# The end of a two-block layer stack summed with tokens on partitions, routing reordered, and zero products placed in TensorE's pauses

## The edit

Four groups of 512-column zero products (keep_busy) stand in TensorE's program: 12 before the constants land, 20 after the input is turned, 8 and 6 in routing. In routing the selection starts from the logits without the squares' sums, TensorE sums the squares itself in 16 small products, VectorE builds the first pick matrix before the rows' low parts, the rows become ready in two halves, the second half is gathered into other PSUM banks, and the gates are worked out after the first gather; there the final gain is also laid out over all partitions. The last expert's result isn't brought back to xt: xt is turned into four PSUM banks with tokens on partitions during the last expert, products with pick_t and the expert's result in two halves are added there, squares, root and scaling are taken from those banks, and the store follows. The wait of all engines for the squares' sums ahead of the branch is gone; GpSimd alone waits there, for the first gather.

```diff
+LAST_BANK = ((3, 6), (7, 2))
+
+
+def keep_busy(k, pe, bank, n):
+
+    for _ in range(n):
+        clear_banks(k, pe, [bank])
...
     pe.wait_ge(sem["zero_set"], 1)
+    keep_busy(k, pe, 7, 12)
     pe.wait_ge(sem["consts_landed"], 16)
...
         mm.then_inc(sem["x_turned"], 1)
+    keep_busy(k, pe, 7, 20)
...
     mm.then_inc(sem["logits_ready"], 1)
-    pe.wait_ge(sem["x_added"], 20)
-    tensor_norm_rows(k, pe, FFN1, 7, k.sq[:, 0, :])
-    for t in range(TT):
-        for half in range(2):
+    for half in range(2):
+        for t in range(TT):
             for c in range(4):
                 mm = pe.transpose(ps[:, 2 * t + half, c * P:(c + 1) * P], k.h32[:, 4 * half + c, t * P:(t + 1) * P], k.const("ident"))
             mm.then_inc(sem["rows_turned"], 1)
+    pe.wait_ge(sem["x_added"], 20)
+    for b in range(4):
+        pe.wait_ge(sem["squared"], SQUARED[FFN1] + b + 1)
+        for c in (2 * b, 2 * b + 1):
+            for t in range(TT):
+                mm = pe.matmul(ps[:, 6 + t, 0:1], k.sq[:, c, t * P:(t + 1) * P], k.const("ones", 1), start=c == 0, stop=c == KD - 1)
+    mm.then_inc(sem["rows_total"], 1)
     chosen = k.routing["chosen"]
     pe.wait_ge(sem["chosen"], 1)
     pe.wait_ge(sem["tables_landed"], 16)
+    pe.wait_ge(sem["rows_root"], 4)
     pe.matmul(ps[:, 6, 0:NE], k.table("before"), chosen[:, 0, :], start=True, stop=True)
     pe.matmul(ps[:, 6, NE:2 * NE], k.const("ones"), chosen[:, 0, :], start=True, stop=False)
     pe.matmul(ps[:, 6, NE:2 * NE], k.table("before"), chosen[:, 1, :], start=False, stop=True)
     pe.matmul(ps[:, 6, 2 * NE:3 * NE], k.const("ones"), chosen[:, 0, :], start=True, stop=False)
     pe.matmul(ps[:, 6, 2 * NE:3 * NE], k.const("ones"), chosen[:, 1, :], start=False, stop=True).then_inc(sem["counted"], 1)
-
-
-def tensor_gather(k, pe, half):
-
-    for f in range(4 * half, 4 * half + 4):
-        out = k.ps[:, 6 + f % 4 // 2, f % 2 * S:(f % 2 + 1) * S]
-        n = 0
+    for c in range(KD):
+        mm = pe.matmul(ps[:, 4 + c // 4, c % 4 * P:(c % 4 + 1) * P], k.param("final2", c).to_broadcast([P, P]), k.const("ident"),
+                       start=True, stop=True)
+    mm.then_inc(sem["gain_turned"], 1)
+    keep_busy(k, pe, 7, 8)
...
+def tensor_gather(k, pe, n):
+
+    for f in range(4 * (n % 2), 4 * (n % 2) + 4):
+        out = k.ps[:, gather_bank(n) + f % 4 // 2, f % 2 * S:(f % 2 + 1) * S]
         for t in range(TT):
-            for part in (k.rows_hi, k.rows_lo):
-                mm = pe.matmul(out, part[:, t, f * P:(f + 1) * P], k.pick[:, t, :], start=n == 0, stop=n == 3)
-                n += 1
+            pe.matmul(out, k.rows_hi[:, t, f * P:(f + 1) * P], k.pick[:, t, :], start=t == 0, stop=False)
+            mm = pe.matmul(out, k.rows_lo[:, t, f * P:(f + 1) * P], k.pick[:, t, :], start=False, stop=t == TT - 1)
     mm.then_inc(k.sem["gathered"], 1)
...
     for half in range(2):
+        pe.wait_ge(k.sem["xg_lo"], e // 2 * 2 + half + 1)
         hi, lo = tensor_slab(k, pe)
...
+    for n, c in ((0, 0), (0, 1), (1, 0), (1, 1)):
+        out, w = k.ps[:, 4 + n, :], slice(n * 512, (n + 1) * 512)
+        pe.matmul(out, a_hi[:, 2 * half + c, :], hi[:, c, w], start=first and c == 0, stop=False, skip_group_check=True)
+        pe.matmul(out, a_hi[:, 2 * half + c, :], lo[:, c, w], start=False, stop=False, skip_group_check=True)
+        mm = pe.matmul(out, a_lo[:, 2 * half + c, :], hi[:, c, w], start=False, stop=False, skip_group_check=True)
+        if last and n == 0 and c == 1:
+            mm.then_inc(k.sem["half_down"], 1)
     mm.then_inc(k.sem["slab_used"], 1)
+
+
+def tensor_turn_sums(k, pe, where):
+
+    t, half = where
+    for c in range(4):
+        pe.matmul(k.ps[:, LAST_BANK[t][half], c * P:(c + 1) * P], k.xt[:, 4 * half + c, t * P:(t + 1) * P], k.const("ident"),
+                  start=c == 0, stop=False, skip_group_check=True)
...
-    pe.wait_ge(sem["rows_ready"], 1)
     for half in range(2):
-        if run or half:
+        if run:
             pe.wait_ge(sem["xg_lo"], 2 * run * pairs + half)
-        tensor_gather(k, pe, half)
-    pe.wait_ge(sem["xg_lo"], 2 * run * pairs + 2)
+        else:
+            pe.wait_ge(sem["rows_ready"], half + 1)
+        tensor_gather(k, pe, run * NE + half)
+    if run == 0:
+        keep_busy(k, pe, 1, 6)
...
+            if last and f in (4, 5, 6):
+                tensor_turn_sums(k, pe, ((0, 0), (0, 1), (1, 0))[f - 4])
             tensor_down(k, pe, 1, 0)
...
-        for half in range(2):
-            tensor_down(k, pe, half, 1)
-        if e % 2 and e < run * NE + NE - 1:
-            pe.wait_ge(sem["xg_lo"], e + 3)
-    pe.wait_ge(sem["ye_lo"], run * NE + NE)
-    tensor_give_back(k, pe, NE)
+        tensor_down(k, pe, 0, 1)
+        if last:
+            tensor_turn_sums(k, pe, (1, 1))
+        tensor_down(k, pe, 1, 1, last=last)
 
 
 def tensor_finish(k, pe):
 
     sem = k.sem
-    tensor_norm_rows(k, pe, FINAL2, 4, k.sq[:, 0, :])
-    for t in range(TT):
-        for half in range(2):
-            pe.wait_ge(sem["h_whole"], 4 * WHOLE[FINAL2] + 2 * half + 2)
-            for c in range(4):
-                mm = pe.transpose(k.ps[:, 2 * t + half, c * P:(c + 1) * P], k.h32[:, 4 * half + c, t * P:(t + 1) * P], k.const("ident"))
-            mm.then_inc(sem["out_turned"], 1)
+    for half in range(2):
+        pe.wait_ge(sem["last_lo"], half + 1)
+        for t in range(TT):
+            out, c = k.ps[:, LAST_BANK[t][half], :], slice(half * 512, (half + 1) * 512)
+            pe.matmul(out, k.pick_t[:, t * P:(t + 1) * P], k.ye_hi[:, c], start=False, stop=False, skip_group_check=True)
+            pe.matmul(out, k.pick_t[:, t * P:(t + 1) * P], k.ye_lo[:, c], start=False, stop=False,
+                      skip_group_check=True).then_inc(sem["out_summed"], 1)
...
+    for half in range(2):
+        for t in range(TT):
+            act.activation(k.rows_hi[:, t, half * 4 * P:(half + 1) * 4 * P], k.ps[:, 2 * t + half, :], ACT.Copy,
+                           scale=k.root[:, t:t + 1]).then_inc(sem["rows_hi"], 1)
+
+
+def scalar_gates(k, act):
+
+    sem, col = k.sem, k.route_columns
     act.wait_ge(sem["top_two"], 1)
     act.activation(col[:, 8:10], col[:, 6:8], ACT.Exp).then_inc(sem["route_exp"], 1)
+    act.wait_ge(sem["gain_turned"], 1)
+    act.activation(k.last_gain[:, :], banks(k, 4, 2), ACT.Copy).then_inc(sem["gain_laid"], 1)
...
+    if run == 0:
+        scalar_gates(k, act)
...
-    scalar_root_rows(k, act, 5, k.ps[:, 4, 0:TT], k.eps)
-    act.wait_ge(sem["root_ready"], 5)
-    for t in range(TT):
-        act.wait_ge(sem["out_turned"], 2 * t + 1)
-        act.activation(k.out_rows[:, t, 0:4 * P], k.ps[:, 2 * t, :], ACT.Copy, scale=k.root[:, t:t + 1]).then_inc(sem["out_copied_scalar"], 1)
+    scalar_table(k, act, ACT.Sqrt)
+    act.wait_ge(sem["slot_gated"], NE)
+    for half in range(2):
+        if half == 0:
+            act.wait_ge(sem["half_down"], 1)
+        else:
+            act.wait_ge(sem["slab_used"], END)
+        c = slice(half * 512, (half + 1) * 512)
+        act.activation(k.ye_hi[:, c], k.ps[:, 4 + half, :], ACT.Copy, scale=k.slot_gate[:, :]).then_inc(sem["last_hi"], 1)
+    for n in range(4):
+        t, half = n % 2, n // 2
+        act.wait_ge(sem["out_summed"], n + 1)
+        last = act.activation(k.out_squares[:, n, :], k.ps[:, LAST_BANK[t][half], :], ACT.Square, accum_out=k.small[:, 2 * t + half:2 * t + half + 1])
+    last.then_inc(sem["out_squared"], 1)
+    act.wait_ge(sem["out_total"], 1)
+    act.activation(k.root[:, :], k.small[:, 4:6], ACT.Sqrt, scale=1.0 / D, bias=k.eps[:, :]).then_inc(sem["rows_root"], 1)
...
-    vector_squares(k, dve, FFN1)
     dve.wait_ge(sem["logits_ready"], 1)
     order.done(dve.tensor_copy(logit[:, :, :], ps[:, 4:6, 0:NE]))
-    vector_root_rows(k, dve, 4)
...
+    vector_root_rows(k, dve, 4)
     dve.wait_ge(sem["counted"], 1)
     order.done(dve.scalar_tensor_tensor(k.places[:, :, 0:NE], ps[:, 6, 0:2 * NE].rearrange("p (t e) -> p t e", t=TT),
                                         1.0, chosen[:, :, :], ALU.add, ALU.mult))
-    placed = order.n
     dve.tensor_reduce(k.total[:, 0:1], ps[:, 6, 2 * NE:3 * NE], AX.X, ALU.max)
-    low_rows(2)
-    order.wait(placed)
+    order.wait()
     order.done(dve.tensor_scalar(k.places[:, :, 0:NE], k.places[:, :, 0:NE], -1.0, None, ALU.add))
-    low_rows(3).then_inc(sem["rows_ready"], 1)
+    vector_pick(k, dve, 0, k.slots(0))
+    for half in range(2):
+        for t in range(TT):
+            c = slice(half * 4 * P, (half + 1) * 4 * P)
+            dve.wait_ge(sem["rows_hi"], 2 * half + t + 1)
+            last = dve.scalar_tensor_tensor(k.rows_lo[:, t, c], ps[:, 2 * t + half, :], k.root[:, t:t + 1],
+                                            k.rows_hi[:, t, c].bitcast(F32), ALU.mult, ALU.subtract)
+        last.then_inc(sem["rows_ready"], 1)
...
+    order.done(dve.tensor_tensor(col[:, 6:8], col[:, 2:4], col[:, 0:2], ALU.subtract))
+    order.wait()
```

(155 more changed lines are left out.)

## The computation

```python
def second_block(x, ...):
    ...
        hn = rms_norm(h, ffn_norm[i])
        ...
            h = h + moe_swiglu(hn, ...)
    return rms_norm(h, final_norm)

def moe_swiglu(h, w_router, w_gate, w_up, w_down):
    logits = (t @ w_router).astype(jnp.float32)
    top_val, top_idx = lax.top_k(logits, TOP_K)            # 2 of 8
    top_w = jax.nn.softmax(top_val, axis=-1)
    ...
    for e in range(N_EXPERTS):
        out = out + gates[:, e:e + 1] * swiglu(t, w_gate[e], w_up[e], w_down[e])

def rms_norm(x, g):
    y = xf * lax.rsqrt(jnp.mean(xf * xf, axis=-1, keepdims=True) + EPS)
    return y * g
```

## Baseline

| what | value |
|---|---|
| median of three executions | 1967.03 us (1960.39 to 1967.33) |
| the profiled execution, its own time | 1969.69 us |
| its span in the trace | 1968.4 us |
| mean granted TensorE clock | 0.982 |
| PE busy | 1914.6 us (97%) |
| DVE busy, ACT busy | 1446.8 us (74%), 1136.8 us (58%) |
| chain of work that ended last | PE 93%, DVE 3%, ACT 2%, issue 1% |
| one slab's high part on ACT (w_hi, line 1025) | 1916 ns |
| one slab's low part on DVE (w_lo, line 1428) | 2295 ns |

### Its profile

One profiled execution on the slowest core, in us unless ns is written; L12 is line 12 of the kernel. 1 busy time (PEld: TensorE's weight loads), 2 busy tenths in 40 slices (PEclk: granted clock), 3 DMA queues, 4 the chain that ended last, 5 costly groups with the idle time before them and its releaser, 6 DMA issues.

```text
span 1968.4 us, 27053 instructions
## 1 busy us (share of the span) xinstructions
PE 1914.6 (97%) x11714; PEld 1700.8 (86%) x11714; DVE 1446.8 (74%) x1151; ACT 1136.8 (58%) x904; POOL 23.8 (1%) x19
## 2 busy tenths in 40 slices
PE   7999999999998999999899999999999999999996
PEld 7999999999996999988788888888888888888885
DVE  5475867556656766543688889888898888988985
ACT  4364555435433444443577767777677767777774
POOL 0011100000000000000000000000000000000000
PEclk8989999999999999999899999999999999999998
DMA  9523565555552565551599999999999999999992
GB/s 301 172 86 129 172 209 193 187 178 172 193 180 78 169 194 177 188 171 65 184 367 359 355 327 359 363 372 354 334 350 367 354 358 343 337 373 365 357 368 82
DMA packets 261743, 503.91 MB, mean 256 GB/s; under 512 B 7744, under 2 KB 106176, under 8 KB 261616
## 3 DMA queue, kind: packets, MB, share of 16 engines
q1 hardware_dynamic: 260976, 499.41, 72.4%
q0 software_dynamic: 496, 2.56, 0.4%
q10 hardware_dynamic: 144, 0.12, 0.0%
HBM read 501.01 MB, written 1.05 MB: 255 GB/s over the span
## 4 chain that ended last, share of the span: by engine, by line
PE 93%; DVE 3%; ACT 2%; issue 1%; DMA 0%; SPq 0%; DVEq 0%; ACTq 0%
PE ps L445 12%; PE ps L447 11%; PE ps L446 11%; PE ps L894 11%; PE ps L895 10%; PE ps L896 10%; PE ps L917 5%; PE ps L916 5%; PE ps L918 5%; PE ps L480 1%; PE ps L904 1%; DVE w_lo L1428 1%; PE ps L881 1%; PE ps L750 1%; PE ps L749 1%
## 5 line engine op out<-in xcount | busy, mean ns | idle before, releaser
L1428 DVE TENSOR_TENSOR w_lo<-raw,w_hi 128x2048 fp32r<-128x2048 f32 x474 | 1086.2, 2295 | 375.9 <-ACT w_hi L1025 373.7
L1025 ACT ACTIVATE w_hi<-raw 128x2048 fp32r<-128x2048 f32 x474 | 907.7, 1916 | 553.7 <-PE ps L447 303.8
L445 PE MATMUL ps<-ht_hi,w_hi 128*128 128x256 f32 x1344 | 382.9, 285 | 0.0
L446 PE MATMUL ps<-ht_lo,w_hi 128*128 128x256 f32 x1344 | 381.8, 284 | 0.0
L447 PE MATMUL ps<-ht_hi,w_lo 128*128 128x256 f32 x1344 | 381.7, 284 | 0.0
L894 PE MATMUL ps<-w_hi,xg_hi 128*128 128x512 f32 x896 | 358.0, 400 | 2.9 <-DVE xg_lo L1961 2.4
L895 PE MATMUL ps<-w_lo,xg_hi 128*128 128x512 f32 x896 | 352.6, 394 | 0.0
L896 PE MATMUL ps<-w_hi,xg_lo 128*128 128x512 f32 x896 | 352.3, 393 | 0.0
L445 PEld LDWEIGHTS ps<-ht_hi,w_hi 128*128 128x128 f32 x1344 | 259.4, 193 | 1.0 <-issue 1.0
L446 PEld LDWEIGHTS ps<-ht_lo,w_hi 128*128 128x128 f32 x1344 | 259.3, 193 | 0.1
L447 PEld LDWEIGHTS ps<-ht_hi,w_lo 128*128 128x128 f32 x1344 | 259.3, 193 | 0.0
(11 more groups left out here) (345 smaller groups left out, 2109.9 us busy)
## 6 DMA issues: line engine op xcount, KB each, us to landing
raw<-in_moe_w_gate SPq DMA_DIRECT2D x112, 1024.0 KB, 6.5
raw<-in_moe_w_up SPq DMA_DIRECT2D x112, 1024.0 KB, 6.5
raw<-in_moe_w_down SPq DMA_DIRECT2D x112, 1024.0 KB, 6.2
raw<-in_w_in SPq DMA_DIRECT2D x28, 1024.0 KB, 5.5
raw<-in_ret_w_in SPq DMA_DIRECT2D x24, 1024.0 KB, 5.2
raw<-in_w_gate_up SPq DMA_DIRECT2D x22, 1024.0 KB, 5.1
raw<-in_w_down SPq DMA_DIRECT2D x11, 1024.0 KB, 4.8
raw<-in_dense_w_gate SPq DMA_DIRECT2D x11, 1024.0 KB, 5.3
```

The lines of the kernel that those rows point to most:

```text
L445: pe.matmul(out, w_hi, x_hi, start=start, stop=False, **kw)
L446: pe.matmul(out, w_hi, x_lo, start=False, stop=False, **kw)
L1025: act.activation(k.hi_slab(n), k.raw_slab(n), ACT.Copy).then_inc(k.sem["split_hi"], 1)
L1428: dve.tensor_tensor(k.lo_slab(n), k.raw_slab(n), k.hi_slab(n).bitcast(F32), ALU.subtract).then_inc(k.sem["split_lo"], 1)
```

## Expected

The prediction took TensorE to bound the kernel almost everywhere, so only three pauses in its chain could pay: 1967 - 2 (start) - 7 (routing) - 5 (end) = 1953 us. Range 1944 to 1962 us with 8 chances in 10.

## Timing with the edit

Faster: a run takes 0.61% less time than it did.

The changed kernel took 1951.9 us (median of six executions, 1949.95 to 1955.95); the kernel before, six executions too, 1963.25 us (1960.39 to 1967.33). The ratio is 0.9939, with a 95% interval of 0.9925 to 0.9954: about 12 us faster.

The account below looks back on a forecast made before the run.

Parts of the forecast that it names:

- The start: First slab's 48 products: zero products just ahead should leave TensorE at full speed there, about 2 us off.
- Routing: Last Fourier product to first expert product: expert start 9 to 10 us earlier, less some 4 us standing; net 7 off.
- The gather was to start about 2 us earlier: In routing: the selection no longer waits for the squares' sums, so the gather can start about 2 us earlier.
- the second half's conversion off the path: In routing, between gather and first expert product: the second half's conversion leaves the path; no size of its own.
- The forecast stand of 4 us for the third slab: In routing: ScalarE and VectorE do the gates before the third slab, so TensorE should stand some 4 us.
- The end: Last product to end of span, 25 us: about 18 us stays, turns add about 1.8 us; net 5 us off.
- TensorE's passage through the branch: At the end: 7.63 us that stays, because TensorE reaches the branch only after its last product.
- the sixteen turns of the sums during the last expert: During the last expert: the sixteen turns of xt add about 1.8 us.
- The forecast's way to no gain: Third slab starved to half clock, zero products delaying first features and gather, branch exposed in full: about 1964 us.

## Review

### Why the total came out as predicted, though its steps did not

The main cause of the 12 us, as far as the runs settle it, is twofold. About half is the end: before, TensorE stood 7.63 us in its passage through the branch after the last work ahead of it; after, 0.20 us of such standing is left there. With the old end put back and the rest kept, the kernel had a ratio of 0.9969 to the kernel before, the whole change 0.9939: the end gives 0.3%, some 6 us, give or take 4 by the two intervals. With the new end kept but all engines made to wait at the branch until the last product, the ratio was 0.9975: no gain of the new end is left that these intervals could show. The other half is the start and routing, 0.9969 with the old end. There either part of the change gives as much: routing's new order alone 0.9966, the zero products alone 0.9963.

The sum forecast was 2 us at the start, 7 in routing and 5 at the end: 14 off 1967, 1953 us. Measured were 1951.9 us and about 12 us off. The total held by luck: two steps erred in opposite directions. By the times alone, some 6 us each for the end and for start and routing, the forecast's 5 and 9 are hardly outside the intervals; it is the traces that show the steps wrong.

The start: 2 us were forecast from zero products ahead of the first slab's products. The 48 products took 5.75 us in place of 7.40 in the profile. The step held; so small a term can't be seen in the total's interval of about 3 us either way.

Routing: 7 us were forecast; the profile has 2.8 (33.6 us from the logits to the third expert slab's first product before, 30.8 after). Four things went wrong in this step.

- The pause between the last Fourier product and the first expert product was read as 29.6 us, from 920.3 us; that was the last product of the first of four banks, and TensorE went on to 924.4, so the pause was 25.5 us.
- The gather was to start about 2 us earlier. Counted from the start of the logits it started 4.6 us later, at 18.5 us in place of 13.9. The selection no longer waits for the squares' sums, but the rows' low parts, which the gather needs, still do: TensorE's own sums end 10.8 us behind the logits' start, those of before 6.9. With the new order alone the gather started at 16.4 us. What the order gains comes behind that: from the gather's first product to the first expert product 5.1 us in place of 11.6, with the second half's conversion off the path, as forecast.
- The laying-out of the final gain was given no price in routing: its 3.59 us on TensorE with 1.73 us of zero products stand ahead of the gather, and 1.01 us on ScalarE ahead of the third slab's rounding. With the old end, and so without the gain's laying-out, routing took 28.0 us.
- New order and zero products were added as if each had its own gain. Alone the order gave 29.4 us, zero products alone 28.6 us, both with the old end 28.0 us. They shorten the same pause. In the old order the gather ran at 0.21 to 0.22 us a product and the first expert's products at 0.43; zero products alone brought them to 0.12 and 0.23, but the new order alone had the expert's at 0.23 too. In the whole change the zero products aren't shown to pay: without them the kernel took 1952.59 us.

The forecast stand of 4 us for the third slab was there, but measured 1.2 us.

The end: 18 us were forecast behind the last expert product, 7.63 of them TensorE's passage through the branch, "which it reaches only after its last product". This is the step that failed. TensorE's first product behind the branch came 0.38 us after its last one ahead of it, and the end took 10.0 us (25.2 before). ScalarE's table load behind the branch ran at 1933 us, 6 us ahead of the last product. Making all engines wait at the branch for the last product brought back 3.65 us of standing on ScalarE and a table load, an idle TensorE of 7.15 us and an end of 18.0 us, which is what the forecast had put there (up to 1.2 us of these 8 are the wait itself, which holds the first half's rounding back). So the passage still costs time where an engine meets it last; in the changed kernel it ran under work already issued. For ScalarE the table load shows that; for TensorE it is read from the 0.38 us. The wait as such isn't the whole of it: in the kernel before with only that wait gone, VectorE still met the branch after its last square and stood 4.25 us. The change also moved the last work ahead of the branch to where it ends early.

That instructions are fetched there is shown: nine instruction packets between 1952 and 1960 us before, six between 1930 and 1938 us after, one in the pause itself. That this fetch is what the engines wait for wasn't tried by itself. The Trainium skill, "Runtime: NRT & Kernel Launch", section "Instruction fetch mechanics", says that a taken branch to a page not on hand forces a DMA fetch before execution goes on; the packets fit that, and the section gives no duration for it. Here the engines stood 3.65 to 7.63 us.

Against the shorter end stands what it costs elsewhere: the sixteen turns of the sums during the last expert were forecast at 1.8 us, and the experts' stretch grew by 3.7 us (985.2 to 988.9), each group of four taking 0.89 us; the gain's laying-out took 2.8 us of routing (30.8 against 28.0). 25.2 less 10.0, less 3.7, less 2.8 leaves 8.7 us in these two traces, and 6 to 7 against the other kernels that have the old end with its wait (22.6 to 23.5 us).

The forecast's way to no gain (a branch exposed in full, a starved third slab at half clock) didn't come: TensorE waited 1.2 us for that slab and went on at full speed.

### What to carry to other kernels

A branch on a value that was known long ago belongs where every engine reaches it while work that it has already issued still runs; ahead of the last chain of small dependent steps its passage stood on the path, here with 4 to 7.6 us. Price a shorter end by its price outside the end too, here 6.5 us of turning and laying-out on the engines that set the pace. Two measures against the same pause need not add up, and here they didn't: measure each alone before summing them. Where a selection is freed of a wait, ask what else behind it still stands in that wait.

### What the runs showed of the hardware

TensorE passed a branch whose passage costs up to 7.63 us elsewhere with 0.38 us between the products on its two sides. The passage through the branch ahead of the old end took 4.04 to 7.63 us of "issue" in the profiled executions of five kernels.

The first 48 products took 5.75 us in the four kernels with zero products ahead of them and 7.38 to 7.75 us in the four without. During routing TensorE was busy 9.56 of 10 us, between 930 and 940 us in the changed kernel, with small products, turns and, at the end, zero products, at a mean granted clock of 0.66, so two thirds of that time at the lower of its two levels (1.2 GHz of 2.4); from 940 to 950 us it was 1.00. Without the zero products it was busy 9.56 of 10 us there too, at 0.50, and its gather behind that ran at 0.12 us a product all the same, so these runs don't show that zero products brought the clock up there. The same 16 products of one column, the squares' sums, took 3.74 us in the changed kernel and 6.63 us in the one without zero products, though in both no zero product stands between the first 20 us and them; why is open.
